# Half-width convolution products among the up products of a hybrid encoder block, their input read back shifted from DRAM

**Trace summary.** The page is one execution under the profiler, slowest core; times in us unless marked ns, Lnnn a source line. Parts: engine busy times, 40 slices in busy tenths (PEclk is TensorE's granted clock), DMA queues, the critical chain, the costliest instruction groups (busy, mean ns, idle before and its releaser), DMA issues.

```text
span 3161.5 us, 51362 instructions; the slowest of 8 cores (3141.0 to 3161.5 us)
## 1 busy us (share of the span) xinstructions
PE 2942.9 (93%) x15435; PEld 1362.1 (43%) x15710; DVE 1931.8 (61%) x3113; ACT 1352.4 (43%) x2045; POOL 1274.7 (40%) x1354
## 2 busy tenths in 40 slices
PE   4598777899999999999999999999999999999988
PEld 2244332344444444444444444444444444444433
DVE  4354655653777557764677637765576646774486
ACT  3585246543353425434263424534253433634151
POOL 6134113164343533365243633454332743434142
PEclk9799899999999999999999999999999999999989
DMA  8798898856665769577675767657694766656543
GB/s 274 275 331 295 312 295 301 288 185 207 184 180 174 222 199 208 178 216 193 202 208 158 217 215 198 185 177 198 208 218 165 217 209 183 188 181 166 193 125 139
DMA packets 270621, 669.29 MB, mean 212 GB/s; under 512 B 99984, under 2 KB 130704, under 8 KB 258192
## 3 DMA queue, kind: packets, MB, share of 16 engines
q1 hardware_dynamic: 232368, 535.16, 57.9%
q0 software_dynamic: 24304, 81.01, 7.9%
q10 hardware_dynamic: 13680, 49.81, 4.0%
HBM read 528.29 MB, written 85.46 MB: 194 GB/s over the span
## 4 chain that ended last, share of the span: by engine, by line
PE 75%; DMA 9%; DVE 4%; POOL 4%; issue 3%; ACT 3%; SPq 0%; ACTq 0%; DVEq 0%; POOLq 0%
PE PS L471 35%; PE PS L569 11%; PE PS L778 8%; PE PS L697 6%; DMA Y<-weights 3%; PE PS L712 3%; PE PS L738 3%; PE PS L535 3%; POOL T L1548 2%; DMA RET<-weights 1%; ACT WR L811 1%; PE PS L622 1%; DMA SF<-weights 1%; PE PS L603 1%; PE PS L618 1%
## 5 line engine op out<-in xcount | busy, mean ns | idle before, releaser
L471 PE MATMUL PS<-BA,WR 128*128 128x512 bf16 x3256 | 738.4, 383 | 48.5 <-DVE FR L1118 34.3
L471 PE MATMUL PS<-BB,WR 128*128 128x512 bf16 x3012 | 688.7, 381 | 25.3 <-ACT BB L831 8.4
L1118 DVE SCALAR_TENSOR_TENSOR FR<-PS,PAR,FR 128x511 f32<-128x511 f32 x704 | 508.0, 746 | 74.5 <-ACT ZHT L1072 35.8
L471 PEld LDWEIGHTS PS<-BA,WR 128*128 128x128 bf16 x3328 | 327.2, 99 | 449.4 <-issue 68.2
L471 PEld LDWEIGHTS PS<-BB,WR 128*128 128x128 bf16 x3072 | 299.3, 98 | 377.6 <-issue 30.2
L569 PE MATMUL PS<-WR,BB 128*128 128x512 bf16 x1997 | 448.3, 381 | 7.9 <-DVE XFS L1115 2.7
L1548 POOL TENSOR_TENSOR RET<-FR 128x512 bf16<-128x512 f32 x176 | 224.3, 1274 | 500.0 <-ACT FR L1059 500.0
L1069 ACT ACTIVATE FR<-PS,PAR 128x512 f32<-128x512 f32 x352 | 272.9, 779 | 243.3 <-PE PS L471 214.4
L1548 POOL TENSOR_TENSOR RET<-XFS 128x512 bf16<-128x512 f32 x128 | 160.2, 1272 | 436.7 <-DVE XFS L1115 435.4
L569 PEld LDWEIGHTS PS<-WR,BB 128*128 128x128 bf16 x2048 | 200.4, 98 | 249.6 <-issue 13.9
L778 PE MATMUL PS<-WR,RET 128*128 128x512 bf16 x1290 | 288.0, 382 | 10.7 <-ACT WR L811 8.5
(11 more groups left out here) (154 smaller groups left out, 3620.8 us busy)
## 6 DMA issues: line engine op xcount, KB each, us to landing
WR<-weights_bf SPq DMA_DIRECT2D x651, 512.0 KB, 4.8
weights_bf<-WR ACTq DMA_DIRECT2D x95, 512.0 KB, 10.5
Y<-weights SPq DMA_DIRECT2D x32, 1024.0 KB, 10.5
RET<-weights SPq DMA_DIRECT2D x29, 1024.0 KB, 12.1
h_kept<-T POOLq DMA_DIRECT2D x32, 512.0 KB, 3.7
T<-h_kept SPq DMA_DIRECT2D x32, 512.0 KB, 7.7
GV<-rowvecs POOLq DMA_DIRECT2D x31, 512.0 KB, 6.8
RET<-UM SPq DMA_DIRECT2D x112, 135.0 KB, 6.8
```

Source lines behind the costliest of these rows:

```text
L471: ins = pe.matmul(out, lhsT=W[:, kt, cols], rhs=X[:, kt, :], start=kt == 0, stop=kt == 7)
L1118: return dve.scalar_tensor_tensor(out=out, in0=in0, scalar=scalar, in1=in1, op0=op0, op1=op1)
```

**Timings so far.**

- median of 3 runs: 3153.91 us (3153.37 to 3166.52)
- profiled execution: 3163.09 us; span of the slowest core 3161.5 us, cores 3141.0 to 3161.5 us
- granted TensorE clock: 0.978 to 0.979 of full speed, all cores
- TensorE busy: 2942.9 us (93%), 15,435 matmuls
- VectorE, ScalarE, GpSimd busy: 1931.8, 1352.4, 1274.7 us (61%, 43%, 40%)
- DMA: 669.29 MB, 212 GB/s; 270,621 packets, 99,984 of them under 512 bytes
- chain that ended last: TensorE 75%, DMA 9%, VectorE 4%, GpSimd 4%

**Reference program.**

```python
D_MODEL = 1024; BATCH = 16; SEQ = 2048; CONV_WIDTH = 31; FFN_HIDDEN = 2816
h = layer_norm(x, g0, b0)
z = h @ w_in
cv, cg, q, k, v, g, ga, gb = jnp.split(z, SPLIT_IDX, axis=-1)
u = cv * jax.nn.sigmoid(cg)
u = causal_depthwise_conv(u, conv_dw_w, conv_dw_b)      # 31 taps per channel
u = jax.nn.silu(layer_norm(u, conv_ln_g, conv_ln_b))
y_conv = u @ w_conv_o + b_conv_o
r = head_group_norm(chunk_retention(rotary(q), rotary(k), v))   # 4 heads
y_ret = (jax.nn.silu(g) * r) @ w_ret_o
mix = jax.nn.sigmoid(ga + ba) * y_conv + jax.nn.sigmoid(gb + bb) * y_ret
h = layer_norm(ALPHA * h + mix @ w_out, g1, b1)
a_gate, a_val = jnp.split(causal_depthwise_conv(h @ w_ffn_up, w3, b3), 2, axis=-1)
f = (jax.nn.silu(a_gate) * a_val) @ w_ffn_down
e = (p @ w_ple) * jax.nn.sigmoid(h @ w_ple_gate + b_ple_gate)
h = layer_norm(ALPHA * h + f + e, g2, b2)
```

**Modification.** The convolution of a tile is done with half as many columns. Tokens are split by parity: a matmul's 32 weight columns are 16 channels times 2 phases (even and odd output tokens), its 128 rows are 2 phases of the input times 4 shifts times 16 channels, and 4 steps of 8 taps cover the 31 taps, over 256 columns. A tile is still 32 matmuls (2 halves of a bank x 4 steps x 4 column groups). For this

- `U` is written split by parity, stored to DRAM once per block (`ud_d`, 1.1 MB), and read back in 16 DMAs of 64 rows (4 shifts x 16 channels) of 4,344 bytes, whose source rows overlap, in place of 32 SBUF-to-SBUF copies of 128 pieces of 1,080 bytes per channel tile. In block 0 the same is done in two halves by GpSimd's queue.
- For blocks 2 to 7 the 8 tiles go one after each pair of up chunks from the fourth on (`jp` 3 to 10), and their evictions and sums go among those of the up products; block 1's convolution stays behind the up products.
- Evictions are two per value and two per square, 256 columns each, because the bias differs by half. The rows for mean and variance are 256 wide.
- The normalised output is in mixed order (16 channels x 2 phases); 16 DMAs of 16 partitions turn it into `BA`, issued among the loads of the next block's weights, and the `co` products read it as `BAV`. They wait for these DMAs (`ba_here`), as does the cast of x into `XB`.

```diff
+            def conv_tile(b, f, W):
+                key = ("dw", b, f)
+                if f == 0:
+                    if b == 0:
+                        pe.wait_ge(ur0_here, 256)
+                    else:
+                        pe.wait_ge(ur_here, 256 * b)
+                if f == 4 and b == 0:
+                    pe.wait_ge(ur0_here, 512)
+                bk = take(key)
+                for gg in range(2):
+                    for kq in range(4):
+                        for q in range(4):
+                            g = 2 * q + gg
+                            ins = pe.matmul(bk[32 * q:32 * q + 32, 256 * gg:256 * gg + 256], lhsT=W[:, (f % 2) * 32 + g * 4 + kq, :],
+                                            rhs=UR[:, f, g, 4 * kq:4 * kq + 256], start=kq == 0, stop=kq == 3)
+                ins.then_inc(P.full_sem(key), 1)
...
-                    bk = take(key)
-                    for kq in range(8):
-                        for g in range(4):
-                            ins = pe.matmul(bk[32 * g:32 * g + 32, :], lhsT=W[:, (f % 2) * 32 + g * 8 + kq, :],
-                                            rhs=UR[f // 4][:, f % 4, g, 4 * kq:4 * kq + 512], start=kq == 0, stop=kq == 7)
-                    ins.then_inc(P.full_sem(key), 1)
+                    conv_tile(b, f, W)
...
-                if b + 1 < nblk:
-                    conv(b + 1)
+                    if 1 <= b < nblk - 1 and jp >= 3:
+                        if jp % 2 == 1:
+                            Wc = chunk(b + 1, ("cw", (jp - 3) // 2), 64, ("dw", b + 1, jp - 2))
+                        conv_tile(b + 1, jp - 3, Wc)
+                if b == 0:
+                    conv(1)
...
+        def ur_from(g, ph, f0, n):
+            c0 = 272 * f0
+            return (RX[64 * ph:64 * ph + 64, 11264 + 2176 * g + c0:11264 + 2176 * g + c0 + n],
+                    bass.AP(ud_d.tensor, 16 * g * 4352 + 2176 * ph + c0, [[1, 4], [4352, 16], [1, n]]))
...
+                for gg in range(2):
+                    hs = slice(256 * gg, 256 * gg + 256)
+                    ins = act.activation(out=Y32[:, f, hs], in_=bank(key)[:, hs], func=AF.Identity, bias=pc("cdb", 2 * f + gg))
+                ins.then_inc(c_y, 1)
...
-                stt(U[:, f, 30:542], FC[:, f % 4, :], 1.0, bank(key)[:], ALU.add, ALU.mult).then_inc(P.free_sem(key), 1)
+                stt(U[:, f, :, 15:271], FC[:, f % 4, :].rearrange("p (t s) -> p s t", s=2), 1.0,
+                    bank(key)[:].rearrange("p (t s) -> p s t", s=2), ALU.add, ALU.mult).then_inc(P.free_sem(key), 1)
...
+            def u_out(half):
+                pool.wait_ge(*P.freed(("cv", 0, 3 + 4 * half)))
+                cols = slice(1088 * half, 1088 * half + 1088)
+                pool.dma_start(out=ud_d.rearrange("p (s c) -> p s c", s=2)[:, :, cols],
+                               in_=UM[:].rearrange("p (s c) -> p s c", s=2)[:, :, cols]).then_inc(u0_out, 16)
...
+            def u_store(b):
+                sp.wait_ge(halo_u, b + 1)
+                sp.wait_ge(*P.freed(("cv", b, 7)))
+                sp.dma_start(out=ud_d, in_=UM[:]).then_inc(u_gone, 16)
+
             def shift_copy(b, i):
                 if i == 0:
-                    sp.wait_ge(halo_u, b + 1)
+                    sp.wait_ge(u_gone, 16 * b)
...
-                sp.dma_start(out=UR[half][32 * tap:32 * tap + 32, :, g, :],
-                             in_=U[32 * g:32 * g + 32, 4 * half:4 * half + 4, tap:tap + 540]).then_inc(ur_here[half], 16)
+                dst, src = ur_from(i // 2, i % 2, 0, 2172)
+                sp.dma_start(out=dst, in_=src).then_inc(ur_here, 16)
+
+            def conv_turn(b, i):
+                if i == 0:
+                    sp.wait_ge(c_silu, 8 * (b + 1))
+                q, gg, ph = i // 4, i // 2 % 2, i % 2
+                r0, r1 = 32 * q + 16 * gg, 32 * q + 16 * ph
+                sp.dma_start(out=BAF[r0:r0 + 16, 2048 * ph:2048 * ph + 2048],
+                             in_=XFS[r1:r1 + 16, 2048 + 2048 * gg:4096 + 2048 * gg]).then_inc(ba_here, 16)
...
-                if name[0] in ("ug", "uv") and name[1] >= 3 and b + 1 < nblk:
-                    k = 2 * (name[1] - 3) + (name[0] == "uv")
-                    for i in range(2 * k, 2 * k + 2):
-                        shift_copy(b + 1, i)
+                if name[0] in ("ug", "uv") and b + 1 < nblk:
+                    at = 2 * name[1] + (name[0] == "uv")
+                    if at == 4:
+                        u_store(b + 1)
+                    first_at, per = (10, 2) if b == 0 else (7, 4)
+                    if 0 <= at - first_at < 16 // per:
+                        for i in range(per * (at - first_at), per * (at - first_at) + per):
+                            shift_copy(b + 1, i)
+                turns = [("v", 2, 0), ("v", 2, 1), ("g", 2, 0), ("g", 2, 1)] if b == 0 else [("v", 0, 1), ("g", 0, 0), ("g", 0, 1), ("q", 1)]
+                if name in turns:
+                    for i in range(4 * turns.index(name), 4 * turns.index(name) + 4):
+                        conv_turn(b, i)
```

More of the change, by code:

```diff
@@ L110, in _vec, with _mixed, _conv_taps, _ident @@
     return np.ascontiguousarray(np.asarray(v, np.float32).reshape(-1, 128).T)
+def _mixed(v):
+    a = np.asarray(v, np.float32).reshape(8, 4, 2, 16).transpose(1, 3, 0, 2)
+    return np.stack([a, a], axis=1).reshape(128, 16)
+def _conv_taps(cw):
+    z = np.zeros((1, 1024), np.float32)
+    w = np.concatenate([z, cw, z])
+    j = np.array([0, 2, 4, 6, 1, 3, 5, 7])[:, None, None]
+    g = np.arange(4)[None, :, None]
+    p = np.arange(2)[None, None, :]
+    a = w[8 * g + j - p + 1].reshape(8, 4, 2, 8, 8, 16)
+    return np.ascontiguousarray(a.transpose(0, 5, 3, 4, 1, 2).reshape(128, 512))
+def _ident():
+    e = np.eye(128, dtype=np.float32)
+    ph = (np.arange(128) // 16) % 2
+    m = (ph[:, None] == ph[None, :]).astype(np.float32) / 1024
+    return np.ascontiguousarray(np.concatenate([e, m], axis=1))
 def _consts():
@@ L542, in conv_stats @@
                     pe.wait_ge(qs_made, b)
-                    for kind, X in (("m", YSB), ("e", QSB)):
+                    for kind, X in (("m", YSB if b == 1 else YSBU), ("e", QSB if b == 1 else QSBU)):
                         key = (kind, b)
                         bk = take(key)
-                        pe.matmul(bk[:], lhsT=ONB[:], rhs=X, start=True, stop=True).then_inc(P.full_sem(key), 1)
+                        for gg in range(2):
+                            ins = pe.matmul(bk[:, 0:256], lhsT=ONB, rhs=X[:, 256 * gg:256 * gg + 256], start=gg == 0, stop=gg == 1)
+                        ins.then_inc(P.full_sem(key), 1)
                     return
@@ L553, in conv_stats @@
                     for f in range(8):
-                        ins = pe.matmul(bk[:], lhsT=ONB[:], rhs=X[:, f, :], start=f == 0, stop=f == 7)
+                        for gg in range(2):
+                            ins = pe.matmul(bk[:, 0:256], lhsT=ONB, rhs=X[:, f, 256 * gg:256 * gg + 256], start=f + gg == 0, stop=f + gg == 8)
                     ins.then_inc(P.full_sem(key), 1)
@@ L851, in conv_out @@
                 act.wait_ge(*P.full(key))
-                if b > 0 and f == 0:
-                    act.wait_ge(f_hid, NJ * b)
-                act.activation(out=Y32[:, f, :], in_=bank(key)[:], func=AF.Identity, bias=pc("cdb", f)).then_inc(c_y, 1)
+                if b == 1 and f == 0:
+                    act.wait_ge(f_hid, NJ)
+                if b > 1 and f == 0 and b + 1 < nblk and not first(b + 1):
+                    act.wait_ge(u_kept, nonfirst(b + 1) + 1)
+                if b > 1 and f >= 2:
+                    act.wait_ge(sq_used, 6 * (b - 2) + max(f - 2, 1))
+                sq = SQR[:, f % 2, :] if b > 1 else SQS[b == 0][:, f, :]
+                for gg in range(2):
+                    hs = slice(256 * gg, 256 * gg + 256)
+                    ins = act.activation(out=Y32[:, f, hs], in_=bank(key)[:, hs], func=AF.Identity, bias=pc("cdb", 2 * f + gg))
+                ins.then_inc(c_y, 1)
                 if b == 0 and f == 0:
@@ L857, in conv_out @@
                         act.wait_ge(h_gone[tt], 16)
-                act.activation(out=SQS[b == 0][:, f, :], in_=bank(key)[:], func=AF.Square, bias=pc("cdb", f)).then_inc(P.free_sem(key), 1)
+                for gg in range(2):
+                    hs = slice(256 * gg, 256 * gg + 256)
+                    ins = act.activation(out=sq[:, hs], in_=bank(key)[:, hs], func=AF.Square, bias=pc("cdb", 2 * f + gg))
+                ins.then_inc(P.free_sem(key), 1)
             def conv_mean(b):
@@ L872, in conv_silu @@
                     act.wait_ge(c_norm, 8 * b + f + 1)
-                    act.activation(out=BA[:, f, :], in_=Y32[:, f, :], func=AF.Silu, bias=pc("clb", f), scale=pc("clg", f)).then_inc(c_silu, 1)
+                    for gg in range(2):
+                        n = 2 * f + gg
+                        ins = act.activation(out=BAM[:, f, gg, :], in_=Y32[:, f, 256 * gg:256 * gg + 256], func=AF.Silu,
```

(79 more changed lines are left out.)

135 lines of the change are left out of this document (70 added, 65 removed).

**Outcome.** The kernel now needs 9.1% more time.

The changed kernel takes 3447.69 us (median of 4 runs, 3445.54 to 3666.47; before 3157.39 in the same comparison): the ratio is 1.0915, 95% interval 1.0895 to 1.0935. It was forecast at 3128 us, and is 290 us slower than before. In the run of 3666.47 us, as in some later ones, the cores of one die ran at a lower clock; such runs are left out of the ratio and of all that follows.

The account below looks back on a forecast made before the run. TensorE was taken to set the pace: 3153.9 us, less 34 (29 from six interleaved blocks at 4.9 us each, about 5 from block 1), plus 8 at the start, gave 3128 us, range 3100 to 3162.

Parts of the forecast that it names:

- the rate of the reads: Reads of U from DRAM beside the weights: near 340 GB/s, last landing near 24 us, first tile due at 27 us.
- one way to end slower: Six interleaved blocks: reads at 230 GB/s or less land 5 to 10 us late, about 3185 us; slower overall had chance 0.15.
- The start: Block 0, where TensorE already waits 17.8 and 23.3 us: two trips through DRAM may add 8 us.
- half as many columns: Each block's convolution: same matmul count, streaming falls to 27 ns each, 7.0 us, and frees 6.9 us.
- tiles that stand alone: Tiles among full products, with weight loads having only 27 ns each to hide in: 2 us per block taken back.
- have slack among the up products: Interleaved blocks: VectorE and ScalarE lose the 15 us in which they caught up, but have slack, so TensorE stays last.

**Why the prediction was wrong.**

**The main cause is that each read ran on 4 of the 16 DMA engines.** It accounts for about 195 of the 290 us. The reads are those that bring the convolution's input `U` back from DRAM, 16 a block, and the source of one is laid out as 4 shifts, then 16 channels, then the row. While nothing but these reads ran, the DMA share was 0.25 at 104 GB/s. The last read landed 65 us after the store of `U` was issued (908 to 973 us), and the six interleaved convolutions waited 179.0 us for them. With the 16 channels outermost, and the same rows, starts and bytes, the share was 1.0 at 257 to 261 GB/s, and the kernel took 3253 us in place of 3448. With each read cut in two and 8 channels outermost, the share was 0.51 at 206 to 208 GB/s while nothing but reads ran, and the kernel took 3293 us. With every source start aligned and the 4 still outermost it took 3454 us, so unaligned starts are not the cause. By the Trainium skill, page "DMA: Bandwidth & Descriptors", section "Why a DMA increments its semaphore by 16 and not by 1", the number of engines of a DMA is the largest one up to 16 that divides the slowest dimension of both access patterns. The traces agree for 4 (share 0.25), for 8 (0.51) and for 16 (1.0).

**The step that failed first** was the rate of the reads: "Reads in rows of 4,344 bytes should move near 340 GB/s", with the last to land near 24 us into the up products, 3 us before the first tile was due. The rate was taken from the length of a row and from a stretch of weight loads, whose outermost dimension is 128 partitions. The diff shows `[[1, 4], [4352, 16], [1, n]]`, and that was read past. The forecast named one way to end slower: reads at 230 GB/s or less that land 5 to 10 us late in each of six blocks, 3185 us in all. Reads that land late is what happened, but their rate was 104 GB/s and the wait 30 us a block; that only a part of the engines might work was in no step.

**The rate was wrong with all engines as well.** With the 16 channels outermost, reads and weights together moved 257 to 261 GB/s at a share of 1.0, not 340: a read packet took 262 ns (median), against 168 with 4 or 8 outermost. What limits it there is not shown. The last read was also issued 22 us into the up products, not 14, and landed at 42 us, not 24, and TensorE still waited 10.9 us per block. With half of each row left out the wait was 1.3 us and a block took 362.4 us, against 365.2 before the change and 372.2 with whole rows. The profile before had a hint of the limit: during the copies its share was 1.04 at 229 to 235 GB/s, and 340 was extrapolated from a stretch with a share of 0.45. Of the 95 us by which the kernel with 16 outermost is slower than the one before, 40 are lost by the start of the first block's gate products, 16 from there to those of the second, and 7 in each of the five blocks that follow.

**Late reads also delay weights.** The forecast let reads and weights share a rate, and did not let weights wait behind reads. In the changed kernel TensorE waited 43.6 us for weights in the interleaved blocks (1.8 us before the change over the same stretch). With the tiles moved behind the up products and the reads left on 4 engines, it waited 187.1 us for weights and none for reads in those blocks, and the kernel took 3465 to 3469 us: a later due time doesn't help.

**The start was forecast at 8 us and cost 28.5.** These 8 us stood for two trips through DRAM, and no row was behind them. The convolution of block 0 stores `U` in two halves and reads each back, among 1 MB loads of fp32 weights. The second store was issued at 82.1 us and took 41.9 us to land; its 16 reads took 9.3 us to issue, and the last landed 13.5 us after that. (The first store landed in 4.7 us; in the kernel before, a copy at about this place took 27.1 us.) TensorE waited 73.2 us for block 0's reads, where it had waited 41.1 us for the copies. What follows starts late by as much: the transposes of block 1's input start at 332.4 us in place of 303.9. With the 16 channels outermost they start at 332.6 us, so the engines are not the cause there. By the first gate products of block 0 the changed kernel is 59 us late; with 16 outermost it is 40, with half rows 20.

**The convolution itself was sized well.** The forecast was 9 us per block for half as many columns (7 us of columns, and 2 for weight loads and for tiles that stand alone). Measured: 0.99 us per tile of 32 matmuls, 31 ns each, 7.9 us per block in place of 13.93. The 6 us saved are in every interleaved block; 37 us of waits for reads and weights and the lower clock after them outweigh them. The rows of one block show what the clock takes. TensorE was idle for 6.8 us, then the granted clock was 0.50, and 32 up products took 9.38 us in place of 7.01. It was idle for 29.2 us more, the clock was 0.50 again, and the first tile took 1.90 us in place of 0.99 and the up products behind it 7.93 in place of 7.01. That is 4 us, and 37 + 4 - 6 = 35 of the 36 us lost a block.

**VectorE and ScalarE "have slack among the up products"** held: once the reads are there, tile and up products alternate at 8.0 us with no wait in between. It did not hold behind the up products. With all tiles there and 16 outermost, ScalarE took 11.8 us from the first to the last of 32 half evictions, against about 8 us of products, and the kernel stayed at 3247 us although it no longer waited for reads after block 0. It had been expected at 3160 to 3180 us.

**What to carry to other kernels.**

Before you price a DMA by bytes and row length, look at the outermost dimension of both sides, and count what share of the engines it can keep busy; in a profile, a stretch where everything waits for a DMA while the DMA share stands at a simple fraction (0.25 here) is the sign. Take the rate of added traffic from a stretch whose share is already near 1, not from an idle one, and ask what is queued behind the transfer. A trip through DRAM among large loads may take far longer than alone: of two stores of half of `U`, one landed in 4.7 us and the other in 41.9.

**What was not expected of the hardware.**

- A slow DMA held up its issuer: handing out a read took 0.5 to 5.7 us of SyncE in the burst for block 2 (median 2.12 us; 1.24 over the span), against a median of 0.59 us with 16 outermost, so the weight loads behind it were also issued late.
- The 4,344-byte packets took 168 ns (median) with 4 and with 8 of 16 engines on them and 262 ns with 16, so four times the engines gave only about two and a half times the rate (104 GB/s for reads alone, 257 to 261 for reads and weights together).
- 32 weight loads of 32 columns and 32 matmuls of 256 columns fit in 0.99 us. Weight loads of 97 ns each stay hidden behind the products of four column groups even at half width, all but 4 ns per matmul (31 ns against 27 for the columns alone).
- A half eviction is not half the price: 256 columns took 476 to 596 ns on ScalarE, where the kernel before took 719 to 723 ns for 512 in the same groups. They overlap, though: back to back, half evictions started 0.36 us apart and whole ones 0.57, so two halves cost 0.71 us against 0.57.
